# The side work of the second expert layer: full-width dispatch, and the previous expert's rows turned before the next one's are gathered

## The chip, the cores and the metric

The kernel runs on one core of a Trainium2 chip. The metric is device microseconds (us) of one execution. A core has a matrix engine (TensorE, in the profile PE, with its weight loads as PEld), a vector engine (VectorE, DVE), a scalar engine (ScalarE, ACT), GpSimd (POOL), and a queue of transfers that SyncE (SP) issues. Each engine works through its own program in order; engines wait for one another by semaphores only.

## The reference

Two transformer blocks run on 256 tokens of width 1024, in float32. The first holds attention, a spatial gate and a mixture of 32 small experts; the second runs two layers, of which the first has a dense network and the last this mixture of 8 experts:

```python
def _moe_swiglu(u, w_router, w_gate, w_up, w_down):
    logits = jnp.dot(xt, w_router).astype(jnp.float32)
    top_logits, top_idx = lax.top_k(logits, TOP_K)              # TOP_K = 2
    top_w = jax.nn.softmax(top_logits, axis=-1).astype(u.dtype)
    ...
    xs = xt[tok]                                                # tokens sorted by expert
    h = jax.nn.silu(lax.ragged_dot(xs, w_gate, group_sizes)) * lax.ragged_dot(xs, w_up, group_sizes)
    ys = lax.ragged_dot(h, w_down, group_sizes) * top_w.reshape(-1)[order][:, None]
    out = jax.ops.segment_sum(ys, tok, num_segments=n_tok)
```

Here the width is 1024, the hidden width 2816, and there are 8 experts. The change touches only this layer.

## The kernel before, in words

The last layer gives each expert 80 slots (`CAP2`). An expert's hidden width of 2816 is cut in two halves, and its three matrices stream from HBM through one buffer in SBUF that holds four rows of a gate quarter, four of an up quarter and eleven of a down half. SP issues a refill of a piece once TensorE has used it (`piece_used`); the 27 pieces of a half are two gate quarters, two up quarters and the down half.

TensorE's loop over the experts i = 1 to 7 holds two rounds of `half_in` (gate and up) and `half_down` (down). The down products lag by one half, so the loop's first `half_down` finishes expert i-1. All these matmuls take 64 columns of weights at a time, one into PSUM partitions 0 to 63 and the next into 64 to 127, and move 80 columns (the slots). One float32 matmul of the program is two matmul instructions on the chip, save transposes, which are one.

At the end of each turn of the loop stands a stretch that this text calls the side work. It shares two PSUM banks, 6 and 7 (`SIDE2`), between nine operations (`side_op` numbers them), each filled by TensorE (`side_full`) and emptied by VectorE (`side_free`):

- `dispatch_to` (TensorE) gathers the next expert's tokens by a product of `h_tok` with the 0/1 matrix `pick`; it fills both banks, four features groups each. `moved` (VectorE, L1504) copies them to `xT`, and ScalarE's `new_rows` copies the first half on to `x_rows`, which `half_in` reads.
- `turned` (TensorE, L1836) transposes the finished rows `yT` of expert i-1; `slotted` (VectorE, L1497) copies them to `y_slot`.
- `combined` (TensorE) brings them back to their tokens with `pickT`, four matmuls of 512 columns, c = 0 to 3, alternating between the banks; `added` (VectorE, L1512) adds each to `x`.
- `weights` (TensorE, L1836) transposes the routing weights `pickw`; `weighted` (VectorE, L1521) copies them to `pickT`.

Beside it VectorE has two steps for the main work: `product` (L1469) multiplies gate and up of the half just done into `hid2`, which the next `half_down` reads, and `up_taken` clears the up banks (L1458), which the next up quarter needs. The expert 0 has only dispatch and weights (ahead of the loop), and behind the loop stands one last `half_down`, `turned` and `combined`, whose `added` also takes statistics for the closing norm. A first dispatch (`START`) opens the layer. Nearly all of TensorE's matmuls are recorded at L1828, a helper.

Of the kernel before, what the change touches and what calls it, by code (L numbers as in the profile page):

```python
# [13 lines left out]
P = 128  # L14
HALF = 64
# [3 lines left out]
TT = T // P  # L19
CH = 512  # L20
# [15 lines left out]
NE2 = 8  # L36
# [10 lines left out]
PER_HALF = 4 * KQ + TH  # L47


def used_by(n, k):  # L50


    first = isinstance(n, int) and n == 0
    return n * PER_HALF + (k + 1 - (0 if first else TH))
# [9 lines left out]
SIDE2 = (6, 7, 6, 7, 6, 7, 6, 7, 6)  # L64
# [64 lines left out]
def build(nc, a, out):  # L129
    with ExitStack() as ctx:  # L130
# [13 lines left out]
        ident = sb("ident", [P, P])  # L144
# [103 lines left out]
        h_tok = view(3072, TT, D)  # L248
        xT = view(5120, KD, SL)
# [82 lines left out]
        def side_op(i, k):  # L332


            if i is START:
                return k
            if isinstance(i, int) and i == 0:
                return {0: 2, 1: 3, 8: 4}[k]
            return i * len(SIDE2) + (k - 4)

        def bank_spans(cap):

# [256 lines left out]
        def _(act):  # L599
# [134 lines left out]
            def second_experts():  # L734
                q = PH[2]
                act.wait_ge(H["fits_ready"], 2)
                flag = act.value_load(fits[0:1, 1:2], min_val=0, max_val=1)
                with act.If(flag == 1):
                    def silu(used):
                        act.wait_ge(piece_used, used)  # L740
                        for b, (at, n) in enumerate(bank_spans(CAP2)):
                            ins = act.activation(gated2[:, at:at + n], ps[:, GATE_BANK + b, 0:n], ACT.Silu)  # L742
                        ins.then_inc(q["silu_done"], 1)

                    def next_rows(c, up_used):

                        for k in range(KQ):
                            act.wait_ge(piece_used, up_used + k)
                            act.activation(x_rows[:, k, :], xT[:, c * KQ + k, 0:CAP2], ACT.Copy).then_inc(rows_ready, 1)  # L749

                    def new_rows(i):
                        act.wait_ge(q["side_free"], side_op(i, 0) + 1)
                        act.activation(x_rows, xT[:, 0:KQ, 0:CAP2], ACT.Copy).then_inc(rows_ready, KQ)
                        act.wait_ge(q["side_free"], side_op(i, 1) + 1)

                    new_rows(START)
                    next_rows(1, KQ + 1)
                    silu(3 * KQ)
                    next_rows(0, 3 * KQ + 1)
                    next_rows(1, used_by(1, KQ))  # L760
                    silu(used_by(1, 3 * KQ - 1))
                    new_rows(0)
                    with act.Fori(1, NE2) as i:
                        next_rows(1, used_by(i * 2, KQ))
                        silu(used_by(i * 2, 3 * KQ - 1))
                        next_rows(0, used_by(i * 2, 3 * KQ))
                        next_rows(1, used_by(i * 2 + 1, KQ))
                        silu(used_by(i * 2 + 1, 3 * KQ - 1))
                        new_rows(i)
                with act.Else():  # L770
                    def silu_all(n):
                        act.wait_ge(sum_free, n * (4 * len(dense_spans)) + 4 * len(dense_spans))
                        act.activation(gate_sum, gate_sum, ACT.Silu).then_inc(q["silu_done"], 1)

                    with act.Fori(0, 2 * NE2) as n:
                        silu_all(n)
# [64 lines left out]
        def _(dve):  # L841
# [598 lines left out]
            def second_slots(q, cap):  # L1440
# [20 lines left out]
                def gates_taken(n):  # L1461
                    dve.wait_ge(q["silu_done"], n + 1)
                    clear(GATE_BANK, gate_clear)

                def product(used):

                    dve.wait_ge(piece_used, used)
                    for b, (at, n) in enumerate(bank_spans(cap)):
                        dve.tensor_tensor(hid2[:, at:at + n], gated2[:, at:at + n], ps[:, UP_BANK + b, 0:n], ALU.mult)\  # L1469
                           .then_inc(q["hid_ready"], 1)  # L1470

                def up_taken(n):
                    dve.wait_ge(q["hid_ready"], n * 2 + 2)
                    clear(UP_BANK, q["up_full"])
# [13 lines left out]
                def taken(ins, n):  # L1488

                    ins.then_inc(q["side_free"], 1)  # L1490
                    dve.wait_ge(q["side_free"], n)

                def slotted(i, first):
                    for half in range(2):
                        n = side_op(i, first + half) + 1
                        dve.wait_ge(q["side_full"], n)
                        taken(dve.tensor_copy(y_slot[0:cap, half * CH:(half + 1) * CH],  # L1497
                                              ps[0:cap, SIDE2[first + half], :]), n)

                def moved(i, cs=(0, 1)):  # L1500
                    for c in cs:
                        n = side_op(i, c) + 1
                        dve.wait_ge(q["side_full"], n)
                        taken(dve.tensor_copy(xT[:, 4 * c:4 * c + 4, 0:cap], ps[:, SIDE2[c], 0:4 * cap]  # L1504
                                              .rearrange("p (a b) -> p a b", a=4)), n)

                def added(i, c, first, last=False):
# [34 lines left out]
                with dve.Fori(1, NE2) as i:  # L1542
                    build_pick(i + 1)
                    gates_taken(i * 2)
                    product(used_by(i * 2, PER_HALF - 1))
                    up_taken(i * 2)
                    y_taken(i - 1)
                    clear_y()
                    gates_taken(i * 2 + 1)
                    moved(i)  # L1550
                    slotted(i, 2)
                    for c in range(4):
                        added(i, c, 4)
                    weighted(i)
                    product(used_by(i * 2 + 1, PER_HALF - 1))
                    up_taken(i * 2 + 1)
                    build_pickw(i + 1)
                dve.wait_ge(piece_used, used_by(2 * NE2, PER_HALF - 1 - 4 * KQ))
                y_taken(NE2 - 1)
                slotted(NE2, 0)  # L1560
                for c in range(4):
                    added(NE2, c, 2, True)

# [255 lines left out]
        def _(pe):  # L1819
# [547 lines left out]
            def second_slots(q, cap):  # L2367
# [33 lines left out]
                                          skip_group_check=True)  # L2401
                        last.then_inc(piece_used, 1)

                def turned(i, first):
                    pe.wait_ge(q["y_free"], i)
                    for half in range(2):
                        pe.wait_ge(q["side_free"], side_op(i, first + half) - (1 if first + half else 0))
                        for j in range(4):
                            last = tr(ps[0:cap, SIDE2[first + half], j * P:(j + 1) * P], yT[:, 4 * half + j, :], ident[:, :])
                        last.then_inc(q["side_full"], 1)  # L2410

                def dispatch_to(i, picks):
                    pe.wait_ge(q["pick_ready"], picks)
                    for b in range(2):
                        if i is not START:
                            pe.wait_ge(q["side_free"], side_op(i, 0))
                        for kt in range(4):
                            for t in range(TT):
                                for c in range(2):
                                    lo = (4 * b + kt) * P + c * HALF  # L2420
                                    last = mm(ps[c * HALF:(c + 1) * HALF, SIDE2[b], kt * cap:(kt + 1) * cap],
                                              h_tok[:, t, lo:lo + HALF], pick[:, t, 0:cap],
                                              start=(t == 0), stop=(t == TT - 1))
                        last.then_inc(q["side_full"], 1)

                def combined(i, first):
                    for c in range(4):
                        pe.wait_ge(q["side_free"], side_op(i, first + c) - 1)
                        t, half = c // 2, c % 2
                        mm(ps[:, SIDE2[first + c], :], pickT[0:cap, t, :], y_slot[0:cap, half * CH:(half + 1) * CH],  # L2430
                           start=True, stop=True).then_inc(q["side_full"], 1)
# [14 lines left out]
                with pe.Fori(1, NE2) as i:  # L2446
                    with pe.Fori(0, 2) as v:
                        half_in(i * 2 + v)
                        half_down(i * 2 + v, i + v)
                    dispatch_to(i, i * 2 + 3)  # L2450
                    turned(i, 2)
                    combined(i, 4)
                    weights(i)
                half_down(2 * NE2, NE2)
                turned(NE2, 0)
                combined(NE2, 2)
                pe.wait_ge(q["side_free"], side_op(NE2, 5) + 1)

# [239 lines left out]
```

## Time and profile before

| | |
|---|---|
| median of 3 runs | 2059.09 us (2054.37 to 2060.02) |
| the profiled execution's own time | 2059.09 us |
| its span in the trace | 2057.4 us |
| TensorE busy | 1957.0 us, 95% |
| VectorE busy | 649.0 us, 32% |
| ScalarE busy | 170.3 us, 8% |
| transfers, mean over the span | 319 GB/s |
| the last expert layer | from 1348.65 us, the first dispatch, to 2057.4 us |

The busy time of TensorE counts matmul instructions with their pipelined ends. In rows of the timeline instructions of one kind are merged: the second figure runs from the first one's start to the last one's end, "x" is their number (some records can be missing), and a bracket tells how long the engine was idle before it and what ended that. "issue" is a wait that the profile shows no releaser for.

### The profile page before, as it was taken

To read this page: it belongs to the slowest core of one execution; us is meant where nothing else is said; L and a number is where in the kernel's file an instruction comes from. 1 tells how busy PE (TensorE), PEld (TensorE's weight loads), DVE (VectorE), ACT (ScalarE), POOL (GpSimd) and SP (SyncE) were. 2 spreads that over 40 slices of the span, in tenths; PEclk is the share of its full clock that TensorE was granted. 3 is DMA by queue.
4 is the path that set the end of the run, shared out by engine and by line. 5 is a ranking of instruction groups with operands and counts; after the bars stand their busy time and mean duration, and the time that the engine had idled before them with its cause. 6 is when DMAs were issued, how large, how long until landed. Compare 5 with 4: busy or idle time off the path is not lost.

```text
span 2057.4 us, 68398 instructions
## 1 busy us (share of the span) xinstructions
PE 1957.0 (95%) x31337; PEld 1570.1 (76%) x31337; DVE 649.0 (32%) x1410; ACT 170.3 (8%) x370; POOL 17.2 (1%) x66
## 2 busy tenths in 40 slices
PE   6999999999999989999999999998999999999996
PEld 4787478777877757747776577487999989999894
DVE  5686332322222241154332522530011210111104
ACT  2002010000000001000000110110000000000000
POOL 1000000000000000000000000000000000000000
PEclk9999999999999999999999999999999999999998
DMA  9999559999999995327756733269999999999993
GB/s 350 314 390 331 215 206 406 421 421 424 421 420 424 422 391 208 119 78 280 263 212 231 267 107 123 102 260 398 400 389 414 399 412 415 413 413 403 410 361 118
DMA packets 179139, 656.00 MB, mean 319 GB/s; under 512 B 16212, under 2 KB 20724, under 8 KB 170868
## 3 DMA queue, kind: packets, MB, share of 16 engines
q1 hardware_dynamic: 170528, 647.41, 80.2%
q0 software_dynamic: 1456, 5.24, 0.7%
q10 hardware_dynamic: 7076, 2.20, 0.5%
q8 instruction: 61, 1.00, 0.2%
q14 instruction: 18, 0.15, 0.0%
HBM read 653.76 MB, written 1.05 MB: 318 GB/s over the span
## 4 chain that ended last, share of the span: by engine, by line
PE 90%; DVE 5%; DMA 2%; issue 2%; ACT 0%; DVEq 0%; SPq 0%
PE ps L1828 88%; DMA ring<-in_moe_w_gate_dram 2%; PE ps L1836 1%; DMA ring<-in_w_ada_dram 1%; DVE stat L1103 0%; DVE arena L1497 0%; DVE hT L991 0%; DVE arena L1303 0%; DVE x L1212 0%; DVE tok L978 0%; DVE tok L1211 0%; DVE newton L971 0%; DVE hT L1086 0%; DVE x L1097 0%; DVE arena L1504 0%
## 5 line engine op out<-in xcount | busy, mean ns | idle before, releaser
L1828 PE MATMUL ps<-arena,ring 128*64 128x80 f32 (+2 forms) x25216 | 875.7, 230 | 23.5 <-issue 17.8
L1828 PEld LDWEIGHTS ps<-arena,ring 128*64 128x64 f32 (+1 forms) x25216 | 858.2, 138 | 50.6 <-issue 41.2
L1828 PE MATMUL ps<-hT,ring 128*128 128x256 f32 (+1 forms) x1680 | 359.9, 386 | 4.1 <-DVE stat L995 2.2
L1828 PEld LDWEIGHTS ps<-hT,ring 128*128 128x128 f32 (+1 forms) x1680 | 308.4, 189 | 51.4 <-issue 4.8
L1828 PE MATMUL ps<-ring,arena 128*64 128x512 f32 (+1 forms) x880 | 273.8, 595 | 1.5 <-DVE stat L1736 1.1
L1828 PE MATMUL ps<-arena 128*128 128x128 f32 (+6 forms) x1576 | 212.6, 313 | 14.8 <-DVE arena L1673 5.6
L1828 PEld LDWEIGHTS ps<-ring,arena 128*64 128x64 f32 (+1 forms) x880 | 104.5, 159 | 150.8 <-issue 147.2
L1828 PEld LDWEIGHTS ps<-arena 128*128 128x128 f32 (+4 forms) x1576 | 141.5, 170 | 68.6 <-issue 30.5
L1458 DVE MEMSET ps<- 128x480 f32 x68 | 28.9, 425 | 278.3 <-ACT arena L742 274.0
L1828 PE MATMUL ps<-ring,hT 128*128 128x512 f32 (+2 forms) x256 | 87.6, 500 | 0.0
L1828 PEld LDWEIGHTS ps<-ring,hT 128*128 128x128 f32 x256 | 46.1, 190 | 38.1 <-issue 36.2
L1376 DVE TENSOR_TENSOR arena<-arena,ps 128x256 f32<-128x256 f32 x32 | 13.5, 421 | 179.2 <-PE ps L1828 179.2
L1303 DVE SCALAR_TENSOR_TENSOR arena<-arena,csT 128x512 f32<-128x512 f32 x84 | 63.2, 752 | 3.0
L1060 DVE SCALAR_TENSOR_TENSOR arena<-ring,csT,arena 128x512 f32<-128x512 f32 x84 | 63.2, 752 | 3.0
L1504 DVE COPY arena<-ps 128x320 f32<-128x320 f32 x18 | 8.8, 491 | 154.2 <-PE ps L1828 154.2
L1469 DVE TENSOR_TENSOR arena<-arena,ps 128x480 f32<-128x480 f32 (+1 forms) x32 | 18.2, 609 | 121.6 <-PE ps L1828 120.7
L749 ACT ACTIVATE arena<-arena 128x80 f32<-128x80 f32 x96 | 25.9, 270 | 356.9 <-PE ps L1828 356.9
L1362 DVE TENSOR_TENSOR x<-x,ps 128x512 f32<-128x512 f32 x68 | 46.8, 688 | 18.9 <-PE ps L1828 18.9
L1395 DVE TENSOR_TENSOR arena<-ps,gB 128x512 f32<-128x512 f32 x32 | 20.6, 686 | 101.4 <-PE ps L1828 101.4
L720 ACT ACTIVATE arena<-ps 128x256 f32<-128x256 f32 x32 | 12.3, 384 | 436.5 <-PE ps L1828 436.5
L1354 DVE COPY arena<-ps 128x512 f32<-128x512 f32 x34 | 23.5, 692 | 46.0 <-PE ps L1828 46.0
L1836 PEld LDWEIGHTS ps<-ident,arena 128*128 128x128 f32 (+1 forms) x156 | 17.0, 132 | 22.3 <-issue 15.5
(324 smaller groups left out, 800.9 us busy)
## 6 DMA issues: line engine op xcount, KB each, us to landing
ring<-in_moe_w_gate_dram SPq DMA_DIRECT2D x128, 704.0 KB, 8.0
ring<-in_moe_w_up_dram SPq DMA_DIRECT2D x128, 704.0 KB, 9.2
ring<-in_moe_w_down_dram SPq DMA_DIRECT2D x176, 512.0 KB, 10.4
ring<-in_w_gate_dram SPq DMA_DIRECT2D x32, 2048.0 KB, 15.2
ring<-in_w_up_dram SPq DMA_DIRECT2D x32, 2048.0 KB, 14.5
ring<-in_w_down_dram SPq DMA_DIRECT2D x32, 2048.0 KB, 12.3
ring<-in_w_in_dram SPq DMA_DIRECT2D x19, 2048.0 KB, 14.0
ring<-in_w_ada_dram SPq DMA_DIRECT2D x12, 2048.0 KB, 15.7
```

What stands on the lines that cost most here:

```text
L720: act.activation(silu_g[:, j % 2, 0:n], ps[:, 6, 0:n], ACT.Silu).then_inc(q["silu_done"], 1)
L749: act.activation(x_rows[:, k, :], xT[:, c * KQ + k, 0:CAP2], ACT.Copy).then_inc(rows_ready, 1)
L1060: ins = dve.scalar_tensor_tensor(out=part, in0=src, scalar=csT[:, m, k:k + 1], in1=part, op0=ALU.mult, op1=ALU.add)
L1303: ins = dve.scalar_tensor_tensor(out=part, in0=src, scalar=csT[:, 1, k:k + 1], in1=part, op0=ALU.mult, op1=ALU.add)
L1354: side_free(q, banks, dve.tensor_copy(xT[:, 4 * c:4 * c + 4, 0:width], ps[:, b, 0:4 * width].rearrange("p (a b) -> p a b", a=4)), i, k + c)
L1362: side_free(q, banks, dve.tensor_tensor(dst, dst, ps[:, b, :], ALU.add), i, k + c)
L1376: dve.tensor_tensor(hid[:, j % 2, 0:n], silu_g[:, j % 2, 0:n], ps[:, 7, 0:n], ALU.mult)\
L1395: ins = dve.tensor_tensor(y_slot[0:width, cols], ps[0:width, 4 + half, :], gB[0:width, 1, cols], ALU.mult)
L1458: ins = dve.memset(ps[:, bank + b, 0:n], 0.0)
L1469: dve.tensor_tensor(hid2[:, at:at + n], gated2[:, at:at + n], ps[:, UP_BANK + b, 0:n], ALU.mult)\
L1828: ins = pe.matmul(*args, **kw)
L1836: ins = pe.transpose(*args)
```

## The change

`dispatch_to` now uses all 128 columns of weights in one matmul in place of two of 64, so 16 matmuls of the program instead of 32 for each expert. The side operations are renumbered: 0 and 1 are the turned rows, 2 and 3 the dispatch. TensorE does `turned` before `dispatch_to`, and VectorE `slotted` before `moved`. `dispatch_to` waits for each bank by itself. VectorE does `product` and `up_taken` ahead of the four `added` and `weighted`. In the last `combined`, c = 0 waits for both halves of `slotted` where it waited for one.

```diff
         def side_op(i, k):
-            if i is START:
-                return k
-            if isinstance(i, int) and i == 0:
-                return {0: 2, 1: 3, 8: 4}[k]
-            return i * len(SIDE2) + (k - 4)
+            return k - 2 if i is START else i * len(SIDE2) + (k - 4) if not isinstance(i, int) or i else \
+                {2: 2, 3: 3, 8: 4}[k]
...
                     gates_taken(i * 2 + 1)
+                    slotted(i)
                     moved(i)
-                    slotted(i, 2)
+                    product(used_by(i * 2 + 1, PER_HALF - 1))
+                    up_taken(i * 2 + 1)
                     for c in range(4):
                         added(i, c, 4)
                     weighted(i)
-                    product(used_by(i * 2 + 1, PER_HALF - 1))
-                    up_taken(i * 2 + 1)
                     build_pickw(i + 1)
...
-                def turned(i, first):
+                def turned(i):
                     pe.wait_ge(q["y_free"], i)
+                    pe.wait_ge(q["side_free"], side_op(i, 0))
                     for half in range(2):
-                        pe.wait_ge(q["side_free"], side_op(i, first + half) - (1 if first + half else 0))
...
                 def dispatch_to(i, picks):
                     pe.wait_ge(q["pick_ready"], picks)
-                    for b in range(2):
+                    for c in range(2):
                         if i is not START:
-                            pe.wait_ge(q["side_free"], side_op(i, 0))
+                            pe.wait_ge(q["side_free"], side_op(i, 2 + c) - 1)
                         for kt in range(4):
                             for t in range(TT):
-                                for c in range(2):
-                                    lo = (4 * b + kt) * P + c * HALF
-                                    last = mm(ps[c * HALF:(c + 1) * HALF, SIDE2[b], kt * cap:(kt + 1) * cap],
-                                              h_tok[:, t, lo:lo + HALF], pick[:, t, 0:cap],
-                                              start=(t == 0), stop=(t == TT - 1))
+                                last = mm(ps[:, SIDE2[2 + c], kt * cap:(kt + 1) * cap],
+                                          h_tok[:, t, (4 * c + kt) * P:(4 * c + kt + 1) * P], pick[:, t, 0:cap],
+                                          start=(t == 0), stop=(t == TT - 1))
                         last.then_inc(q["side_full"], 1)

                 def combined(i, first):
                     for c in range(4):
-                        pe.wait_ge(q["side_free"], side_op(i, first + c) - 1)
+                        pe.wait_ge(q["side_free"], side_op(i, first + c) - (0 if first + c == 2 else 1))
...
-                    dispatch_to(i, i * 2 + 3)
-                    turned(i, 2)
+                    turned(i)
+                    dispatch_to(i, i * 2 + 3)
                     combined(i, 4)
                     weights(i)
```

On TensorE, the side work of a turn of the loop stood like this before. The names are the PSUM tensor `ps`, the activations in `arena` and the identity `ident`; the shape is that of the output.

```order
L2416 ISA [waits pick_ready_moe2]
L1828 MATMUL ps<-arena 64x80 [waits side_free_moe2]
L1828 MATMUL ps<-arena 64x80 x15
L1828 MATMUL ps<-arena 64x80 [waits side_free_moe2]
L1828 MATMUL ps<-arena 64x80 x15
L2407 REGISTER_ALU [waits y_free_moe2]
L1836 MATMUL ps<-ident,arena 80x128 [waits side_free_moe2]
L1836 MATMUL ps<-ident,arena 80x128 x3
L2407 REGISTER_ALU
L1836 MATMUL ps<-ident,arena 80x128 [waits side_free_moe2]
L1836 MATMUL ps<-ident,arena 80x128 x3
L2428 REGISTER_ALU
```

The dispatch is two runs of 16 narrow matmuls, then come the two sets of transposes. In the changed kernel the same place reads:

```order
L2402 ISA [waits y_free_moe2]
L1832 MATMUL ps<-ident,arena 80x128 [waits side_free_moe2]
L1832 MATMUL ps<-ident,arena 80x128 x7
L2409 ISA
L2412 REGISTER_ALU [waits pick_ready_moe2]
L1824 MATMUL ps<-arena 128x80 [waits side_free_moe2]
L1824 MATMUL ps<-arena 128x80 x7
L2412 REGISTER_ALU
L1824 MATMUL ps<-arena 128x80 [waits side_free_moe2]
L1824 MATMUL ps<-arena 128x80 x7
L2422 REGISTER_ALU
```

The eight transposes moved to the front, and each bank's dispatch is eight wide matmuls with a wait of its own. On VectorE the changed order, from the copies of the turned rows (L1494) over those of the dispatch (L1500) on, is:

```order
L1500 COPY arena<-ps 128x4x80 [waits side_full_moe2,side_free_moe2]
L1464 ISA [waits side_free_moe2]
L1466 TENSOR_TENSOR arena<-arena,ps 128x480 [waits piece_used]
L1466 TENSOR_TENSOR arena<-arena,ps 128x400
L1470 ISA
L1455 MEMSET ps 128x480 [waits hid_ready_moe2]
L1455 MEMSET ps 128x400
L1506 REGISTER_ALU
L1508 TENSOR_TENSOR x<-x,ps 128x512 [waits side_full_moe2]
```

The two products and the two clears stand directly ahead of the first `added` (L1508); before, they stood behind the last `weighted`.

## Rows read from the trace of the kernel before

**Rows 1.** The page: TensorE's busy time, and the transfers' share by slices.
```profile
PE 1957.0 (95%) x31337; PEld 1570.1 (76%) x31337; DVE 649.0 (32%) x1410; ACT 170.3 (8%) x370; POOL 17.2 (1%) x66
...
DMA  9999559999999995327756733269999999999993
```

**Rows 2.** Windows, side work to side work: busy of engines, PEclk, DMA share, GB/s.
```profile
1506.15:1590.85 84.70, 83.09 (x2201) 78.28 (x2197) 13.19 (x28) 5.64 (x17) 0.00 (x0) 1.00 1.00 399
...
1675.67:1759.44 83.77, 82.53 (x2200) 78.09 (x2198) 13.18 (x28) 5.64 (x17) 0.00 (x0) 1.00 1.02 413
...
1928.26:2012.68 84.42, 83.06 (x2201) 78.30 (x2197) 13.18 (x28) 5.64 (x17) 0.00 (x0) 1.00 0.95 375
```

**Rows 3.** Timeline of TensorE, main work: start, length, instructions, idle before.
```profile
1427.97 4.59 PE L1828 MATMUL ps<-arena,ring 128*64 128x80 f32 x126 [1.04 <-issue]
...
1469.34 36.98 PE L1828 MATMUL ps<-arena,ring 128*64 128x80 f32 x1056 [0.35 <-issue]
...
1552.24 12.39 PE L1828 MATMUL ps<-arena,ring 128*64 128x80 f32 x352 [0.20 <-issue]
```

**Rows 4.** Timeline of all engines, the side work of i = 1.
```profile
1506.15 2.39 PE L1828 MATMUL ps<-arena 128*64 128x80 f32 x64
1507.47 0.49 DVE L1504 COPY arena<-ps 128x320 f32<-128x320 f32 x1 [17.35 <-PE ps L1828]
...
1508.47 1.29 PE L1836 MATMUL ps<-ident,arena 128*80 128x128 f32 x8
...
1509.19 1.41 DVE L1497 COPY arena<-ps 80x512 f32<-80x512 f32 x2
...
1509.93 3.89 PE L1828 MATMUL ps<-arena 80*128 80x512 f32 x8 [0.17 <-DVE arena L1497]
...
1511.10 0.69 DVE L1512 TENSOR_TENSOR x<-x,ps 128x512 f32<-128x512 f32 x1 [0.50 <-PE ps L1828]
...
1511.96 0.69 DVE L1512 TENSOR_TENSOR x<-x,ps 128x512 f32<-128x512 f32 x1 [0.17 <-PE ps L1828]
...
1513.82 0.41 PE L1836 MATMUL ps<-ident,arena 128*80 128x128 f32 x2
...
1515.07 36.98 PE L1828 MATMUL ps<-arena,ring 128*64 128x80 f32 x1056 [0.83 <-issue]
1515.23 1.14 DVE L1469 TENSOR_TENSOR arena<-arena,ps 128x480 f32<-128x480 f32 x2
1516.54 0.88 DVE L1458 MEMSET ps<- 128x480 f32 x2 [0.17 <-DVE arena L1469]
1516.98 4.89 SPq L477 DMA_DIRECT2D ring<-in_moe_w_gate_dram  x4
```

**Rows 5.** Timeline of weight loads, 128 columns wide: few moving columns, then 128.
```profile
1342.73 0.30 PEld L1828 LDWEIGHTS ps<-chosen_by,strict 128*128 128x128 f32 x2
1342.96 0.53 PEld L1828 LDWEIGHTS ps<-chosen_by,ones 128*128 128x128 f32 x4
1343.40 0.30 PEld L1828 LDWEIGHTS ps<-ident 128*128 128x128 f32 x2
```

**Rows 6.** Timeline, first expert layer: its dispatch, 128 wide, 128 moving columns.
```profile
564.40 3.65 PEld L1828 LDWEIGHTS ps<-arena 128*128 128x128 f32 x32
```

**Rows 7.** Windows: the queue behind the side work of i = 1 and 2.
```profile
1517.00:1518.00 1.00, 1.00 (x36) 1.00 (x32) 0.97 (x5) 0.00 (x0) 0.00 (x0) 1.00 0.36 98
...
1516.98:1590.85 73.87, 73.29 (x2065) 71.96 (x2062) 6.08 (x17) 5.17 (x16) 0.00 (x0) 1.00 1.00 400
...
1601.75:1675.67 73.92, 73.29 (x2064) 71.95 (x2061) 6.05 (x16) 5.17 (x16) 0.00 (x0) 1.00 1.01 405
```

**Rows 8.** Timeline of TensorE, the last down half behind the loop.
```profile
2022.57 12.39 PE L1828 MATMUL ps<-arena,ring 128*64 128x80 f32 x352 [1.79 <-DVE arena L1469]
```

**Rows 9.** Timeline, the start of the layer: first copy, first gate matmul.
```profile
1350.03 0.49 DVE L1504 COPY arena<-ps 128x320 f32<-128x320 f32 x1 [0.96 <-PE ps L1828]
...
1351.81 10.58 PE L1828 MATMUL ps<-arena,ring 128*64 128x80 f32 x299 [0.72 <-DVE ps L1458]
```

More of the change, by code:

```diff
@@ L751, in new_rows @@
                     def new_rows(i):
-                        act.wait_ge(q["side_free"], side_op(i, 0) + 1)
+                        act.wait_ge(q["side_free"], side_op(i, 2) + 1)
                         act.activation(x_rows, xT[:, 0:KQ, 0:CAP2], ACT.Copy).then_inc(rows_ready, KQ)
-                        act.wait_ge(q["side_free"], side_op(i, 1) + 1)
+                        act.wait_ge(q["side_free"], side_op(i, 3) + 1)
                     new_rows(START)
@@ L1491, in taken, with slotted @@
                     dve.wait_ge(q["side_free"], n)
-                def slotted(i, first):
+                def slotted(i):
                     for half in range(2):
-                        n = side_op(i, first + half) + 1
+                        n = side_op(i, half) + 1
                         dve.wait_ge(q["side_full"], n)
-                        taken(dve.tensor_copy(y_slot[0:cap, half * CH:(half + 1) * CH],
-                                              ps[0:cap, SIDE2[first + half], :]), n)
+                        taken(dve.tensor_copy(y_slot[0:cap, half * CH:(half + 1) * CH], ps[0:cap, SIDE2[half], :]), n)
                 def moved(i, cs=(0, 1)):
                     for c in cs:
-                        n = side_op(i, c) + 1
+                        n = side_op(i, 2 + c) + 1
                         dve.wait_ge(q["side_full"], n)
-                        taken(dve.tensor_copy(xT[:, 4 * c:4 * c + 4, 0:cap], ps[:, SIDE2[c], 0:4 * cap]
+                        taken(dve.tensor_copy(xT[:, 4 * c:4 * c + 4, 0:cap], ps[:, SIDE2[2 + c], 0:4 * cap]
                                               .rearrange("p (a b) -> p a b", a=4)), n)
@@ L1559, in second_slots @@
                 y_taken(NE2 - 1)
-                slotted(NE2, 0)
+                slotted(NE2)
                 for c in range(4):
@@ L2402, in half_down @@
                         last.then_inc(piece_used, 1)
-                def turned(i, first):
+                def turned(i):
                     pe.wait_ge(q["y_free"], i)
+                    pe.wait_ge(q["side_free"], side_op(i, 0))
                     for half in range(2):
-                        pe.wait_ge(q["side_free"], side_op(i, first + half) - (1 if first + half else 0))
                         for j in range(4):
-                            last = tr(ps[0:cap, SIDE2[first + half], j * P:(j + 1) * P], yT[:, 4 * half + j, :], ident[:, :])
+                            last = tr(ps[0:cap, SIDE2[half], j * P:(j + 1) * P], yT[:, 4 * half + j, :], ident[:, :])
                         last.then_inc(q["side_full"], 1)
@@ L2454, in second_slots @@
                 half_down(2 * NE2, NE2)
-                turned(NE2, 0)
+                turned(NE2)
                 combined(NE2, 2)
```

## Prediction, made before the changed kernel ran

> **What bounds the kernel now.** I read the page first: TensorE is busy for 95% of the span, and the transfers stand at nine tenths in the last quarter of it, which is the layer of the change [rows 1]. So two things are near their limit there, and the question is which of them sets an expert's time. Six turns of the loop, from side work to side work, take from 1506.15 to 2012.68, that is 506.53 us or 84.42 us each [rows 2]. TensorE's own part of a turn, without any wait for weights, is the sum of three stretches. The first half of an expert runs from 1515.07 to 1552.24, 37.17 us. A second half that didn't wait ran from 1469.34 to 1506.15, 36.81 us. The side work runs from 1506.15 to 1515.07, 8.92 us [rows 3, 4]. Together that is 82.90 us, so 1.52 us of a mean turn are waits for weights inside the main work. The DMA share is 1.00 to 1.02 in two of the three turns shown [rows 2]. The layer is bounded by TensorE's chain with the side work in it, and the queue behind it has next to no slack.
>
> Then the timeline of the side work, to see who is late for whom [rows 4]. The narrow dispatch, 64 instructions, takes 2.32 us up to the first transpose at 1508.47. After that TensorE and VectorE hand two banks to and fro: the copies of the turned rows take 1.41 us for two, `combined` starts 0.05 us after the first of them, and each `added` takes 0.69 us, less than the 0.86 us between the starts of the first two. So `combined` is paced by TensorE and hardly stops. The product (1.14 us) and clears (0.88 us) of VectorE lie at 1515.23 to 1517.42, beside the next gate quarter, where nobody waits for them.
>
> **The change part by part.** I follow one turn from its start, time 0, with the durations of [rows 4].
>
> *Turned rows first.* The two sets of transposes take 1.29 us now with a stop between them, so one set is ready after about 0.64 us. `slotted` starts some 0.15 us later, at 0.79, and its two copies of 0.69 us end at 1.48 and 2.20. Nothing hides this: the dispatch needs the very bank that is being emptied, and starts at 1.53 instead of at 0. Before, the same copies lay behind the dispatch and cost only the short wait ahead of `combined`.
>
> *Wide dispatch.* The instructions fall from 64 to 32. What one costs is the disputed price, since no row has this shape with 80 moving columns. From below: the narrow ones go every 36 ns (2.32 us by 64), and a wide one could keep that pace if only the number of instructions counted. In between: two narrow ones lie side by side in the array, so one wide one may take the time of such a pair, 73 ns. From above: where 128 columns of weights are loaded for very few moving columns, two loads start 0.23 us ahead of the next group and four 0.44 us, so 0.11 us each [rows 5]; in the first layer's dispatch, with 128 moving columns, 32 loads take 3.65 us, 0.114 us each [rows 6]. Both wide rows, on either side of 80 moving columns, say the same, and I take 0.11 us: the load of 128 columns is what is paced, and narrow halves load beside each other. One bank is 16 instructions, 1.76 us. The first bank runs from 1.53 to 3.29 and is seen by VectorE 0.16 us later (today the first 32 instructions, 1.16 us, are followed by `moved` at 1.32). `moved` copies from 3.45 to 3.94; the second bank ends at 5.05, its `moved` runs from 5.21 to 5.70.
>
> The Trainium skill, in "TensorE: Matmul & The Clock Gate", section "LDWEIGHTS (loading the stationary operand)", says that a load's time goes by its columns over 1.2 GHz, and not by the contraction rows. By it a load of 128 columns takes 107 ns, and the dispatch would be 3.4 us instead of my 3.52; it speaks against widening.
>
> *Product and clears ahead of the adds.* `combined` c = 0 and 1 need only the emptied banks: they start at 5.05 and about 5.9, and end by 6.8. c = 2 needs the first `added`, and that now stands behind the product and the clears. These start at 5.85 and end, with the 0.17 us between them, at 8.04. `added` 0 then runs from about 8.10 to 8.79, c = 2 starts at 8.84, is seen after 1.17 us (1509.93 to 1511.10) and added from 10.01 to 10.70, and `weights` starts at 10.83, where it started at 7.67 (1513.82 less 1506.15). So TensorE stands idle for two us in the middle. What lay beside the gate quarter at no cost is on the path. Its gain, up banks clear earlier, is worth nothing where the up quarter comes only 6 us after the gate quarter's start. The price from both sides: no less than nothing if the copies were far ahead, no more than its whole 2.19 us; here all of it counts, because the adds have nothing else to hide behind.
>
> *Behind it.* From `weights` to the first gate matmul it is 1.25 us (1513.82 to 1515.07), unchanged. The next expert's rows come from ScalarE after the first `moved`, at about 4, long before they are needed. The side work becomes 12.08 us, 3.16 us more than 8.92.
>
> *What the queue makes of it.* SP cannot issue the next gate refill before TensorE has used a piece, 1.91 us behind the side work's end (1516.98). In the turn of i = 1 the queue had already run low there, with a share of 0.36 from 1517 to 1518, and yet the stretch from that issue to the next side work took 73.87 us, about as long as the 73.92 us of the following turn, where the queue was hardly ever dry [rows 7]. So a queue that runs dry here costs no more than a turn of 84.70 us, 0.28 us above the mean of 84.42 [rows 2], but longer side work isn't paid back by fewer waits: the refills behind it start from the first release, not from an earlier time. I take 84.70 + 3.16 = 87.86 us a turn, 3.44 us more. From the other side, if all waits for weights vanished, a turn would be 82.90 + 3.16 = 86.06 us, 1.64 us more.
>
> *The ends.* The last side work is followed by the last down half at 2022.57, 9.89 us after its start at 2012.68; 1.79 us of that is a wait for the product, which is now done early [rows 8]. The start moves to 12.08 all the same, so 2.2 us are lost and not 3.16. The opening dispatch shows its first bank 16 x 0.11 + 0.16 = 1.92 us after 1348.65 instead of at 1350.03, so 0.6 us later, and the first gate matmul at 1351.81 waits for the clear behind that copy [rows 9]: 0.6 us. The dispatch of expert 0 is 1.2 us longer, but the main work behind it waits for weights anyway (1.04 us before 1427.97, and four more such gaps up to 1469) [rows 3], so I count nothing; it costs 1.2 us if that cover is gone. The last `combined` waits for one more copy, 0.7 us.
>
> The sum: 6 x 3.44 = 20.6, and 2.2 + 0.6 + 0.7 = 3.5, together 24.1 us. The profiled execution took 2059.09 us, 1.7 us more than its span, and is itself the median, so the forecast is 2083.2 us.
>
> **The rivals.**
>
> *The queue pays part back* (2072). Six turns at 1.64 us more make 9.8 us, with 3.5 for the ends 13.3 us: 2072.4 us. For it speaks the share of 1.02 in the fastest turn, 83.77 us [rows 2]; a longer rest may let the queue refill what it lacks. Against it, the 73.87 us after a dry queue [rows 7].
>
> *A wide matmul costs a pair of narrow ones* (2074). At 73 ns a bank takes 1.17 us, and everything behind it comes 1.2 us earlier: the side work is 10.9 us, 1.97 us more. Six turns at 2.25 us, 1.0 at the last one, nothing at the start and 0.7 at the end make 15.2 us, 2074.3 us. It holds if the moving columns set the pace; rows 5 speak against it.
>
> *Not slower: half the instructions at the narrow pace* (about 2060). At 36 ns a bank takes 0.58 us; `moved` would end at 3.5, the adds start at 5.9, `weights` at 8.6, and the side work be 9.8 us, 0.9 us more. TensorE's own turn would be 83.8 us, still under 84.42, so the waits for weights swallow it. The last side work ends where it does now, the start gains 0.5, the end costs 0.7: within 1 us of today. It decides from where the added side work stays under the 1.52 us of waits, at some 57 ns a wide matmul, and it needs the queue to pay back in full; nothing in rows 5 and 6 comes near that pace.
>
> The Trainium skill has a rule that gives this pace: in "TensorE: Matmul & The Clock Gate", section "Back-to-back issue gap", a lone matmul's gap is the moving columns over 2.4 GHz plus 2.5 ns. By it the 80 columns take 36 ns and the dispatch 1.15 us, which is this rival.
>
> *More than forecast* (above 2090). If VectorE's hand-overs each cost a little more, or waits for weights grow behind the longer rest, another microsecond a turn gives 2090.
>
> **How the numbers follow.** The forecast has 0.70, the queue's pay-back 0.11, the pair's pace 0.07, the narrow pace 0.08, more than forecast 0.04. A measurement can tell about 0.3% here, 6.2 us, from no change. Forecast, pay-back, pair and more are all beyond that: 0.92, of which I take off 0.02 for what I haven't seen. The narrow pace is within it, 0.07, with 0.03 for faster. The range goes from 2070, below the two middle cases, to 2090, half a microsecond more in each of the seven side works and some longer waits for weights.
>
> **What would show it.** In the changed profile the dispatch should be 32 instructions 0.11 us apart, starting 1.5 us into the side work; the side work 12.1 us instead of 8.9; a gap of about 2 us on TensorE ahead of `combined` c = 2, released by VectorE's `added`, with product and clears directly before; the turns 87.9 us apart, with the DMA share falling for some microseconds behind each side work; the first half of each expert still 37.2 us. I am wrong if the dispatch's pace is 73 ns or less, if the turns come 86 us apart with full transfers, or if the gap at c = 2 is absent.

## The result, and the profile after

The changed kernel takes 2093.01 us (median of 4 runs, 2085.76 to 2098.47) against 2059.56 us: 1.0166 of the time before, with an interval of 1.013 to 1.0202. It is slower by 33 us. The forecast had 24 and a range that ended at 2090, so the direction held and the size fell outside the range. The side work grew as forecast; something behind it was not in the forecast.

Laying the two traces side by side at the starts of the side work shows where the 35.5 us between the spans (2092.9 and 2057.4) lie. From the first dispatch to the first side work the changed kernel takes 0.7 us longer, from there to the last side work 29.5 us (536.06 for 506.53), and from there to the end 6.8 us; it had begun the layer 1.5 us earlier.

The windows of the six turns of the changed kernel, from side work to side work, answer to [rows 2]; columns are length, busy of PE, PEld, DVE, ACT and POOL with counts, PEclk, DMA share, GB/s:

```profile
1505.32:1595.53 90.21, 87.44 (x2165) 81.98 (x2163) 13.44 (x28) 5.64 (x17) 0.00 (x0) 0.96 0.94 375
1595.53:1683.06 87.53, 84.27 (x2164) 79.69 (x2162) 13.45 (x28) 5.64 (x17) 0.00 (x0) 1.00 0.98 394
1683.06:1773.19 90.13, 87.43 (x2166) 81.75 (x2163) 13.43 (x28) 5.64 (x17) 0.00 (x0) 0.96 0.97 386
1773.19:1861.29 88.10, 84.37 (x2165) 79.69 (x2163) 13.43 (x28) 5.64 (x17) 0.00 (x0) 1.00 0.98 391
1861.29:1951.11 89.82, 87.24 (x2165) 81.50 (x2163) 13.42 (x28) 5.64 (x17) 0.00 (x0) 0.96 0.97 386
1951.11:2041.38 90.27, 87.21 (x2165) 82.41 (x2163) 13.43 (x28) 5.64 (x17) 0.00 (x0) 0.96 0.90 350
```

Two kinds of turn stand here. Two have the full clock and take 87.53 and 88.10 us, 87.8 on the mean, where the forecast said 87.86. Four have a mean clock of 0.96 and take 90.1 us on the mean. What happens in those shows in shorter windows, of the first turn's side work and the main work behind it, and last of the same place in the second turn:

```profile
1513.00:1515.00 2.00, 0.92 (x2) 0.40 (x3) 1.69 (x4) 0.00 (x0) 0.00 (x0) 0.93 1.02 408
1515.00:1517.00 2.00, 2.00 (x3) 0.66 (x3) 0.69 (x1) 0.00 (x0) 0.00 (x0) 0.50 0.43 174
...
1519.00:1521.00 2.00, 2.00 (x36) 2.00 (x34) 0.65 (x3) 0.00 (x0) 0.00 (x0) 0.50 0.00 0
1521.00:1523.00 2.00, 2.00 (x56) 2.00 (x54) 0.00 (x0) 0.00 (x0) 0.00 (x0) 0.86 0.49 87
...
1609.00:1611.00 2.00, 2.00 (x64) 2.00 (x61) 0.00 (x0) 0.00 (x0) 0.00 (x0) 1.00 0.35 51
```

The granted clock falls to 0.50, the lower level of 1.2 GHz, near 1514.7 and comes back near 1521.5. At 0.50 TensorE starts 36 matmuls in two microseconds, at 1.00 it starts 64. The stop of TensorE ahead of `combined` c = 2 ended at 1514.09, 0.6 us before the fall; in the three other turns that fell, the clock fell between 0.3 us before the end of this stop and 2.0 us after it. When it fell in the first turn, the queue was still full (share 1.02 from 1513 to 1515), and its rest came later. This is the second turn's side work, at full clock; it answers to [rows 4]:

```profile
1595.53 1.07 PE L1832 MATMUL ps<-ident,arena 128*80 128x128 f32 x8
...
1596.20 1.50 DVE L1494 COPY arena<-ps 80x512 f32<-80x512 f32 x2 [17.65 <-PE ps L1832]
1596.94 3.87 PEld L1824 LDWEIGHTS ps<-arena 128*128 128x128 f32 x34 [0.60 <-DVE arena L1494]
1596.94 5.58 PE L1824 MATMUL ps<-arena 128*128 128x80 f32 x36 [0.34 <-DVE arena L1494]
1598.99 0.49 DVE L1500 COPY arena<-ps 128x320 f32<-128x320 f32 x1 [1.30 <-PE ps L1824]
...
1600.85 0.49 DVE L1500 COPY arena<-ps 128x320 f32<-128x320 f32 x1 [1.36 <-PE ps L1824]
...
1601.47 1.14 DVE L1466 TENSOR_TENSOR arena<-arena,ps 128x480 f32<-128x480 f32 x2
1602.78 0.88 DVE L1455 MEMSET ps<- 128x480 f32 x2 [0.17 <-DVE arena L1466]
1603.57 1.49 DVE L1508 TENSOR_TENSOR x<-x,ps 128x512 f32<-128x512 f32 x2
...
1604.30 1.98 PE L1824 MATMUL ps<-arena 80*128 80x512 f32 x4 [1.78 <-DVE x L1508]
...
1606.28 0.41 PE L1832 MATMUL ps<-ident,arena 128*80 128x128 f32 x2
...
1607.57 37.02 PE L1824 MATMUL ps<-arena,ring 128*64 128x80 f32 x1056 [0.87 <-issue]
```

The reader is to see three things. The dispatch starts 1.41 us into the stretch (forecast 1.53). The two copies of its banks start 1.86 us apart, 0.116 us for each of 16 wide matmuls (forecast 0.11). And product and clears stand ahead of the first add, with TensorE idle for 1.78 us, until 1604.30. `weights` starts at 10.75 us (forecast 10.83), the side work is 12.04 us (forecast 12.08).

### The profile page after: what moved, and what is told of

Its sections match the earlier page's. It is cut to its first block, busy times and chain, and to the rows that moved or that the text cites. A ratio compares the mean times of both kernels' runs of the same rounds, so it can differ in the third digit from the quotient of the medians.

```text
span 2092.9 us, 67815 instructions
## 1 busy us (share of the span) xinstructions
PE 1985.1 (95%) x31049; PEld 1596.1 (76%) x31049; DVE 650.7 (31%) x1410; ACT 170.2 (8%) x370; POOL 17.3 (1%) x66
## 4 chain that ended last, share of the span: by engine, by line
PE 89%; DVE 6%; DMA 2%; issue 2%; DVEq 0%; ACT 0%; SPq 0%
PE ps L1824 88%; DMA ring<-in_moe_w_gate_dram 2%; PE ps L1832 1%; DMA ring<-in_w_ada_dram 1%; DVE arena L1494 0%; DVE ps L1455 0%; DVE stat L1100 0%; DVE arena L1300 0%; DVE hT L988 0%; DVE x L1209 0%; DVE tok L975 0%; DVE x L1508 0%; DVE arena L1466 0%; DVE tok L1208 0%; DVE newton L968 0%
## 5 line engine op out<-in xcount | busy, mean ns | idle before, releaser
L1824 PEld LDWEIGHTS ps<-arena,ring 128*64 128x64 f32 (+1 forms) x25216 | 868.6, 139 | 46.2 <-issue 36.3
L1824 PE MATMUL ps<-arena,ring 128*64 128x80 f32 (+2 forms) x25216 | 885.8, 232 | 18.8 <-issue 15.0
L1824 PE MATMUL ps<-arena 128*128 128x128 f32 (+7 forms) x1288 | 231.9, 347 | 27.9 <-DVE x L1508 12.5
L1824 PEld LDWEIGHTS ps<-arena 128*128 128x128 f32 (+4 forms) x1288 | 154.5, 191 | 84.9 <-issue 32.5
L1392 DVE TENSOR_TENSOR arena<-ps,gB 128x512 f32<-128x512 f32 x32 | 20.6, 686 | 101.4 <-PE ps L1824 101.4
L1494 DVE COPY arena<-ps 80x512 f32<-80x512 f32 x16 | 11.0, 687 | 124.3 <-PE ps L1832 123.4
```

The costliest lines, as they stand in the source:

```text
L1392: ins = dve.tensor_tensor(y_slot[0:width, cols], ps[0:width, 4 + half, :], gB[0:width, 1, cols], ALU.mult)
L1824: ins = pe.matmul(*args, **kw)
```

## The experiments

All times below are medians, and the ratio is to runs of the kernel before on the same chip. Its own median was 2059.6 us beside the changed kernel; 2062.2 beside filled_gap, narrow_kept, late_product and wide_only; 2061.3 beside filled_half, turned_first_only, early_product_only and spread; 2059.7 beside early_filled and spread_rolled. So differences between two rows are good to a few microseconds only. Each kernel has one profile, and turns are the differences between starts of side work in each profile.

| kernel | us | ratio, interval | side work, us | six turns, mean (range), us |
|---|---|---|---|---|
| changed | 2093.0 | 1.0166, 1.013 to 1.0202 | 12.0 to 12.9 | 89.3 (87.5 to 90.3) |
| filled_gap | 2080.1 | 1.0101, 1.0063 to 1.0139 | 12.0 | 87.9 (87.5 to 88.5) |
| filled_half | 2082.4 | 1.0099, 1.0072 to 1.0127 | 12.0 | 87.7 (87.4 to 88.1) |
| narrow_kept | 2084.4 | 1.0124, 1.0087 to 1.0161 | 10.7 | 88.4 (86.5 to 88.9) |
| late_product | 2069.8 | 1.0048, 1.0026 to 1.007 | 10.2 | 85.9 (85.4 to 86.3) |
| wide_only | 2068.9 | 1.0039, 1.0018 to 1.0059 | 10.3 | 86.1 (85.6 to 86.4) |
| turned_first_only | 2064.8 | 1.0015, 1.0 to 1.003 | 8.9 | 84.8 (84.7 to 84.9) |
| early_product_only | 2086.2 | 1.0116, 1.0092 to 1.014 | 10.7 | 88.3 (86.2 to 89.1) |
| early_filled | 2069.9 | 1.0059, 1.0037 to 1.008 | 10.7 | 86.4 (86.1 to 86.6) |
| spread | 2139.9 | 1.0377, 1.0355 to 1.04 | 10.5 | 97 |
| spread_rolled | 2051.6 | 0.9969, 0.9952 to 0.9987 | 7.1 | 83.6 |

**Theory and rival.** The theory: beyond the longer side work, the stop that the early product makes lets TensorE's clock fall. The rival: the long turns come from the queue running dry behind the longer side work.

**filled_gap** puts work, and nothing else, into the stop:

```diff
+                        if c == 2 and first == 4:
+                            for _ in range(8):
+                                mm(ps[:, Y_BANK + 1, 4 * cap:4 * cap + P], ident[:, :], ident[:, :], start=True, stop=True)
                         pe.wait_ge(q["side_free"], side_op(i, first + c) - (0 if first + c == 2 else 1))
```

The extra matmuls open a new accumulation in a bank that also collects half of the down products, so it is not a bank that nobody reads, as the text below has it. The output of this kernel and of the two others that have them is off from the reference's by a relative 0.074, most likely because part of the down sum is lost; no run separates this. No instruction of the main work is left out, so the times can be compared.

> The changed kernel, with eight extra float32 matmuls of the identity by itself (128 moving columns, into spare columns of a PSUM bank that nobody reads) put into TensorE's idle 1.8 us ahead of combined c = 2. They should take 8 x 0.23 = 1.8 us, so the side work stays at 12.0 us. If the idle gap is what lets TensorE's clock fall to 1.2 GHz (0.50) behind it, PEclk stays at 1.00 in all turns, the turns are all 87.5 to 88.1 us as the two at full clock in the changed kernel, and the time is 2083 us. The rival, that the turns of 90 us come from the queue of transfers running dry: nothing changes, 2093 us with a spread of turns from 87.5 to 90.3.

Measured 2080.1 us, and no turn with a fall. The side work's middle and the windows of its first and last turn:

```profile
1595.01 1.95 PE L1824 MATMUL ps<-ident 128*128 128x128 f32 x16
...
1596.96 1.98 PE L1824 MATMUL ps<-arena 80*128 80x512 f32 x4
...
1500.20:1588.18 87.98, 86.15 (x2180) 81.64 (x2178) 13.46 (x28) 5.64 (x17) 0.00 (x0) 1.00 0.98 390
1939.72:2027.51 87.79, 86.09 (x2182) 81.64 (x2179) 13.43 (x28) 5.64 (x17) 0.00 (x0) 1.00 0.91 358
```

TensorE does 16 more instructions, `combined` c = 2 starts 8.78 us into the side work as it did in the changed kernel (8.77), and the clock is 1.00 in all six turns. The queue has as long a rest: in the first two stretches of two microseconds behind the second side work its share is 0.24 and 0.56, against 0.26 and 0.55 in the changed kernel's second turn. So the queue is not what made the long turns. More work made the kernel 13 us faster, and the six turns average 87.9 us, the forecast's 87.86.

**filled_half** has four such matmuls in place of eight.

> The changed kernel with four extra identity matmuls in the idle time ahead of combined c = 2 instead of eight, so 0.9 of the 1.8 us are filled; as with eight, they open a new accumulation in the bank that also holds the down products, whose sums are then not those of the reference. Clock theory: half the idle time may be short enough, PEclk 1.00 in the turns and 2080 us as with eight; if any longer stop is enough for a fall, turns of 90 us come back and the time is 2085 to 2093 us.

Measured 2082.4 us, turns of 87.4 to 88.1 us, all at full clock. What is left of the stop in the second side work:

```profile
1601.09 1.05 PE L1824 MATMUL ps<-ident 128*128 128x128 f32 x8
1603.03 1.98 PE L1824 MATMUL ps<-arena 80*128 80x512 f32 x4 [0.89 <-DVE x L1508]
```

Filling half of the stop was enough.

**late_product** takes the cause of the stop away.

```diff
                     moved(i)
-                    product(used_by(i * 2 + 1, PER_HALF - 1))
-                    up_taken(i * 2 + 1)
                     for c in range(4):
                         added(i, c, 4)
                     weighted(i)
+                    product(used_by(i * 2 + 1, PER_HALF - 1))
+                    up_taken(i * 2 + 1)
```

> The changed kernel with product and up_taken put back behind weighted on VectorE; the rest of the change stays. combined c = 2 then waits for added 0 alone. My timeline gives weights at 8.95 and a side work of 10.2 us (12.0 in the changed kernel, 8.9 before). Clock theory: no idle gap of 1.8 us is left, no turn falls to half clock, turns of 85.7 to 86.0 us, and 2070 us in all. Rival, the long turns come from the wide dispatch or the queue: some turns still 2 us longer than others, 2076 us or more.

Measured 2069.8 us, side work 10.15 us, turns of 85.4 to 86.3 us with no fall in any, as expected; the early product alone accounts for some 23 of the 33 us. (A fall of 3.4 us came behind the last side work, outside the six turns; more on it below.)

**narrow_kept** undoes the wide dispatch alone, with `for h in range(2)` and columns `lo:lo + HALF` back inside its loop.

> The changed kernel with the dispatch in narrow halves of 64 columns again (64 instructions). If a wide matmul costs 0.11 us against 0.073 for a pair of narrow ones, the side work is 1.2 us shorter, 10.9 us. The idle gap ahead of combined c = 2 stays near 2 us, so by the clock theory half-clock turns stay too (about 2.4 us each in some four of six): 2083 us. If the wide matmuls are what lets the clock fall, all turns stay at full clock and are 86.5 us: 2074 us.

Measured 2084.4 us and a side work of 10.68 us. One turn has the full clock and takes 86.46 us, five take 88.4 to 88.9. So the falls don't need wide matmuls, and those cost 1.3 us a turn (12.0 less 10.7).

**wide_only** is the kernel before with the dispatch in wide matmuls and nothing else.

> The kernel before with nothing changed but the dispatch, in wide matmuls of 128 columns. Dispatch 3.5 us instead of 2.3, side work 10.1 us instead of 8.9, no idle gap beyond 0.9 us, so by the clock theory PEclk 1.00 in every turn, turns of 85.5 to 86 us, and 2069 us. If the queue pays the 1.2 us back, turns stay at 84.4 and the time at 2061 us. If wide matmuls let the clock fall, above 2078 us.

Measured 2068.9 us. The timeline of one of its side works:

```profile
1593.49 3.80 PE L1828 MATMUL ps<-arena 128*128 128x80 f32 x32
1597.13 1.38 PE L1836 MATMUL ps<-ident,arena 128*80 128x128 f32 x8
1598.68 3.89 PE L1828 MATMUL ps<-arena 80*128 80x512 f32 x8 [0.17 <-DVE arena L1497]
```

From the dispatch's start to the first transpose it is 3.64 us for 32 wide matmuls, 0.114 each, where 64 narrow ones took 2.32 us [rows 4]. Half the instructions take 1.57 times as long. The Trainium skill's rule for weight loads ("TensorE: Matmul & The Clock Gate", section "LDWEIGHTS (loading the stationary operand)"), 107 ns for 128 columns, agrees with this 114 ns; its rule in "Back-to-back issue gap", 36 ns for 80 moving columns, is for a lone matmul without the time of its weight load, as the section says, and does not describe these. The 2068.9 us are also what was expected without any pay-back by the queue: with it they would have been 2061.

**turned_first_only** has the changed order of transposes and dispatch with the other two parts undone.

> The changed kernel with a narrow dispatch and with product behind weighted: of the change only the order turned before dispatch is left. My timeline gives weights at 7.8 us and a side work of 9.0 us, as before (8.9), so this part costs nothing in the loop and 0.7 us at the closing combined; turns of 84.5 us, PEclk 1.00, no more than 2 us above the kernel before. If having the copies of the turned rows ahead of the dispatch were a cost of its own, as their 1.5 us at the front would have it, side work of 10.4 us and 2070 us.

Measured 2064.8 us, ratio 1.0015 (1.0 to 1.003), side work 8.93 us. The side work is as long as before, as expected; with 84.8 us the turns of this profile are 0.4 us longer. Its end costs more than the 0.7 us I gave it, and the total of 3 us (0 to 6 by the interval) is near the 2 us expected. The closing `combined` in this kernel is

```profile
2044.89 7.20 PE L1824 MATMUL ps<-arena 80*128 80x512 f32 x8 [1.13 <-DVE arena L1494]
```

where before it began at 2037.43 and its last matmuls ended at 2041.84, 4.41 us. The longer wait at its front, 1.13 us for 0.41, is followed by half clock from 2044.7 on, and from the last transposes to the end of the span it is 24.0 us for 21.5. The last down half ran at half clock for 3.4 us as well. The three parts of the change, each alone, add up: 1.16% for the early product (next run), 0.39% for the wide dispatch and 0.15% for this order make 1.70%, and the changed kernel is 1.66% slower.

**early_product_only** moves product and clears in the kernel before, and nothing else.

> The kernel before with nothing changed but VectorE's order: product and up_taken ahead of the four adds. Dispatch narrow and first, as before. combined c = 2 waits for added 0 behind 2.2 us of product and clears: weights at about 9.5 us, side work 10.8 us instead of 8.9, with an idle gap of some 2 us. Clock theory: this order alone brings half-clock stretches in most turns, turns of 88.7 us with and 86.5 without, 2082 us in all. If the falls need the transposes at the front or the wide dispatch too, no turn falls: turns of 86.5 us, 2073 us.

Measured 2086.2 us. One of its slow side works, and the windows of its one turn at full clock and of the turn with that side work:

```profile
1691.12 2.02 PE L1828 MATMUL ps<-arena 80*128 80x512 f32 x4 [1.64 <-DVE x L1512]
...
1509.11:1595.30 86.19, 83.17 (x2200) 78.33 (x2197) 13.45 (x28) 5.64 (x17) 0.00 (x0) 1.00 0.98 392
1683.68:1772.78 89.10, 85.99 (x2200) 80.97 (x2198) 13.43 (x28) 5.64 (x17) 0.00 (x0) 0.96 0.98 388
```

The order alone brings both costs: 1.75 us of side work a turn and a fall in five of six turns, which adds 2.5 us each.

**early_filled** is this kernel with the eight extra matmuls in its stop.

> The kernel before with product and up_taken ahead of the adds (as early_product_only), and with eight identity matmuls in the idle time ahead of combined c = 2; they open a new accumulation in the bank that also holds the down products, so those sums are not the reference's. Clock theory: side work stays at 10.7 us, PEclk 1.00 in all turns, turns of 86.3 us (as the one at full clock in early_product_only, 86.19), and 2086.2 less 5 x 2.5, 2073.5 us. Rival, the long turns have another cause in VectorE's order: still 88.7 us a turn and 2086 us.

Measured 2069.9 us with every turn between 86.1 and 86.6 us at full clock, 3.6 us under what I expected. Filling the stop gives 16 us back here by the medians, 12 by the ratios (1.0116 and 1.0059). So the falls hang on the stop in both kernels.

**after_again** is the changed kernel in one more execution.

> The changed kernel once more, for one profile. Clock theory: the turns come in two kinds, 87.5 to 88.1 us at PEclk 1.00 and about 90.1 us at 0.96, but how many and which ones may differ from the first profile (four of six). If the falls were bound to certain turns by the data or the queue, the same first, third, fifth and sixth turns are long.

Measured 2095.2 us. Its fourth and fifth turns:

```profile
1777.03:1867.25 90.22, 87.43 (x2164) 81.78 (x2163) 13.43 (x28) 5.64 (x17) 0.00 (x0) 0.96 0.97 384
1867.25:1955.13 87.88, 84.38 (x2165) 79.69 (x2162) 13.43 (x28) 5.64 (x17) 0.00 (x0) 1.00 0.99 394
```

Five turns fell here and one did not, the fifth, which had fallen in the first profile. Which turns fall is not fixed by the program. The changed kernel's spread of 13 us between runs says nothing on this, as the kernel before spreads as widely (2052.3 to 2065.9 us in 20 runs), and no turn fell in its profile.

**spread** was to beat both: the transposes of the turned rows lie ahead of an expert's second `half_down`, so that the copies are hidden beside it.

```diff
-                    with pe.Fori(0, 2) as v:
-                        half_in(i * 2 + v)
-                        half_down(i * 2 + v, i + v)
-                    dispatch_to(i, i * 2 + 3)
-                    turned(i, 2)
-                    combined(i, 4)
+                    half_in(i * 2)
+                    half_down(i * 2, i)
+                    half_in(i * 2 + 1)
+                    turned(i, 0)
+                    half_down(i * 2 + 1, i + 1)
+                    combined(i, 2)
+                    dispatch_to(i, i * 2 + 3)
                     weights(i)
```

VectorE's copies and adds follow in the same order, and the side operations are renumbered.

> A version meant to beat both, made from the kernel before: the turned rows are transposed between an expert's second half_in and half_down, so that their copies lie beside the down products; combined follows half_down directly, then the narrow dispatch and weights. The inner loop over the two halves is written out. Side work at the end of a turn: four matmul pairs at 0.88, dispatch 2.3, weights and loop 1.25, together 7.1 us instead of 8.9, and 0.8 us of transposes inside; TensorE's own turn 82.0 us. If TensorE's chain and the waits for weights both set a turn, as in the forecast (dry queue not paid back), turns fall by 1 us, 2053 us. If the queue sets it at 413 GB/s for 34.6 MB, 83.8 us a turn, 4 us less, 2055 us; if the queue is the bound at what it reached, 84.4 and no change.

Measured 2139.9 us, where 2053 to 2061 was expected. The first gate matmuls behind a side work, and the page's row of instruction transfers:

```profile
1624.24 12.61 PE L1828 MATMUL ps<-arena,ring 128*64 128x80 f32 x309 [3.89 <-issue]
...
q8 instruction: 151, 2.47, 0.5%
```

A turn takes 97 us. The stops at the end of a turn, 3.9 to 4.0 us, are the longest of many: from 1500 to 2000 TensorE stood still for 59.9 us in 39 stops without a releaser. In every turn the granted clock also fell, for 3.4 to 6.8 us.

**spread_rolled** keeps the order and restores the inner loop, with `turned` under `pe.If(v == 1)`.

> The order of spread, with the inner loop over the two halves kept as a loop and the transposes of the turned rows under a branch in it. In spread TensorE stood still for 3.9 us at each turn's end without a releaser, and the page counted 151 transfers of instructions instead of 61. If that was the code of a longer loop being loaded, the count is back near 61, the side work is 7.1 us or a little more, and turns are 83.8 us by the queue's rate or 83.4 by TensorE's chain: 2055 to 2060 us. If the order itself was at fault, it stays at 2140 us.

Measured 2051.6 us, ratio 0.9969 (0.9952 to 0.9987), a little under the 2055 to 2060 expected. The end of one turn and the beginning of the next, its stretch of six turns, and the same row of the page:

```profile
1586.06 6.32 PE L1828 MATMUL ps<-arena 80*128 80x512 f32 x72
1592.31 0.42 PE L1836 MATMUL ps<-ident,arena 128*80 128x128 f32 x2
1593.24 37.20 PE L1828 MATMUL ps<-arena,ring 128*64 128x80 f32 x1056 [0.51 <-issue]
...
1502.09:2003.90 501.81, 497.63 (x13166) 470.44 (x13164) 79.11 (x168) 33.85 (x102) 0.00 (x0) 1.00 1.00 405
...
q8 instruction: 61, 1.00, 0.2%
```

The side work is 7.18 us and six turns take 501.81 us, 83.6 each, against 84.42 before. It is the one kernel here that is faster than the kernel before, by 0.3%. So the order of spread was sound, and the written-out loop cost it 88 us by the medians, 84 by the ratios. In the same 500 us TensorE here stood still for 4.0 us without a releaser. That the difference is code being loaded is what the counts of 151 and 61 and these stops point to; it is not shown, and no run separated it from later weights and the falls of the clock.

## Why the prediction was wrong in size

The forecast left out a term, the clock. It is the step under "Product and clears".

**The bound: right.** TensorE's chain with the side work set the time, with the queue close behind.

**Turned rows first: right.** The dispatch started at 1.41 us for 1.53, and the order by itself left the side work at 8.93 us (turned_first_only).

**Wide dispatch: right.** Forecast 0.11 us for a wide matmul, measured 0.114 to 0.116. Both bounds below it, 36 and 73 ns, were refuted.

**Product and clears ahead of the adds: the step that failed.** Its first half held: they lie on the path, and the side work is 12.04 us. But I wrote that TensorE would stand idle for two microseconds and priced only those; the price of the clock behind the stop was put at nothing, without a reason. In four of six turns it fell to 1.2 GHz for 6.8 us. That cost 2.3 us each (90.1 less 87.8), 9.2 us in all, which is the difference between the forecast's turns and the measured ones within 0.3 us: 6 x 3.44 = 20.6 forecast, 29.5 measured. That the stop is the cause is shown by filling it, in two kernels: of 18 turns with the stop filled none fell, and of 24 with the stop open 19 did.

**The queue not paying back: right.** Full-clock turns were 87.8 us for 87.86, 87.9 in filled_gap and 87.7 in filled_half. The rival of 2072 us, in which the waits vanish, needed 86.06.

**The ends: mis-sized.** The start cost 0.7 us for 0.6, and expert 0 nothing, as forecast. From the last side work to the end I had 2.9 us and it was 6.8: the last side work 2.6 (forecast 2.2), the last down half 1.7 (also partly at half clock) and the closing 2.5 (forecast 0.7), again with the clock at 0.50. The first expert's main work had a fall too, near 1388, which cost nothing that shows, as it lay among waits for weights.

**The rivals.** The pair's pace (73 ns) and the narrow pace (36 ns) are refuted by 0.114 us. "More than forecast" was where it went, but for other reasons than I gave, slower hand-overs or more waits for weights; neither was seen.

**Open.** Why the same stop lets the clock fall in one turn and not in the next. Stops of like length on weights did both: in the changed kernel one of 2.28 us ahead of 1387.52 was followed by half clock, one of 2.21 us ahead of 1436.74 was not. Ahead of the last down half TensorE waits 1.8 us for the product where this lies late; half clock followed, for 3.4 us, in late_product and turned_first_only, and did not in the kernel before and wide_only. The closing stop of 1.13 us was followed by half clock in the changed kernel, turned_first_only and filled_gap, and not in filled_half, narrow_kept, late_product and after_again. So part of what the ends cost is chance from one execution to the next. No run here separates the length of a stop from what TensorE does around it.

## What to carry to other kernels

A stop of TensorE in a busy stretch can have two prices, as here, its own length and the half clock that may follow; read the granted clock of the work behind it, and test it by filling the stop with matmuls of no use. Work of another engine that nobody waits for belongs behind the copies that TensorE does wait for. When a loop of thousands of matmuls is written out for an order's sake, look at the instruction transfers on the page before judging the order.

## What the runs showed of the hardware that I had not expected

A stop of 1.64 to 1.78 us in otherwise busy work was followed by 6.8 us at 1.2 GHz in 19 of 24 turns, and in none of six when four extra matmuls, 0.9 us of them, filled half of it. Two 64-column matmuls side by side start in 73 ns, one of 128 columns takes 114 ns with the same 80 moving columns. And writing out an inner loop of two cost 84 to 88 us, with 90 more transfers of instructions; that these are the cause is not shown.
